# Second feed-forward: 16 of 22 up and gate strip pairs as seven half-size products each

## What was changed

The groups become 6, 8, 8. The first group stays as it was. For the 16 hidden strips of the other two groups, the up and gate strips of one hidden strip form the columns of a 2 by 2 block matrix (input channels halved: up and gate), and the rows form another (input channels halved, tokens halved at 264). The pair is computed as seven products of 4 chunks and 264 columns, three passes each. GpSimd makes four sums of weight blocks for each pair. The rows are multiplied by the norm's weight and by rsq once, during the first down product, and split anew; four sums of row blocks are made by GpSimd then, and split. ScalarE copies partial results between banks and computes the first tap; VectorE adds the halves. Areas of 7 blocks alternate between pairs (in qq and res), and pairs alternate between PSUM banks 0 to 3 and 4 to 7. Rounded weights get three places instead of two. The loops over the strips of groups 1 and 2 are written out.

```diff
-FFN2_GROUPS = (8, 8, 6)
+FFN2_GROUPS = (6, 8, 8)
...
-        wh, wl = sb("wh", [P, 2, KC, P], F32R), sb("wl", [P, 2, KC, P], F32R)
+        wh, wl = sb("wh", [P, 3, KC, P], F32R), sb("wl", [P, 3, KC, P], F32R)
...
 (SyncE)
+            def glu_area(m):
+                q, n0 = glu_pair(m)[:2]
+                if m == 0:
+                    sp.wait_ge(sums_done, 4)
+                elif m == 1:
+                    sp.wait_ge(t_made, T_BEFORE_GLU + 4)
+                    sp.wait_ge(in_ready, X_BEFORE_GLU + KC)
+                else:
+                    sp.wait_ge(lo_done, glu_pair(m - 2)[1] + 2)
+                load_area(q, n0)
...
 (ScalarE)
+            for m in range(GLU_PAIRS):
...
+                glu_hi(m, 2)
+                glu_copy(m, "x", "a", 1)
+                if k:
+                    glu_gelu(m - 1)
+                glu_hi(m, 3)
+                act.wait_ge(st_mm, 5 * q + 2)
+                nc.scalar.activation(e_part, glu_bank(m, "e"), ACT.Copy).then_inc(evicted[0], 1)
+                glu_copy(m, "a", "b", 3)
+                if k:
+                    glu_value_hi(m - 1)
+                if k < n_g - 1:
+                    glu_hi(m + 1, 0)
+                act.wait_ge(st_mm, 5 * q + 4)
+                nc.scalar.activation(tmp[:, m % 2, 0:HALF], glu_bank(m, "x"), ACT.Copy).then_inc(evicted[1], 1)
+                if k < n_g - 1:
+                    glu_hi(m + 1, 1)
...
+                glu_first_tap(m)
...
 (VectorE)
+            for c in range(KC):
+                nc.vector.scalar_tensor_tensor(out=res[:, c, :], in0=res[:, c, :], scalar=wcol("norm_ffn_pre_2", c),
+                                               in1=rsq[:, :], op0=ALU.mult, op1=ALU.mult).then_inc(mix_added, 1)
...
+            for m in range(GLU_PAIRS):
...
+                if k == 0:
+                    glu_lo(m, 1)
+                    glu_lo(m, 0)
+                    tiles_taken(g - 1, FFN2_GROUPS[g - 1])
+                else:
+                    glu_taps(m - 1)
+                glu_lo(m, 2)
+                if k:
+                    glu_values(m - 1)
+                glu_lo(m, 3)
+                if k:
+                    glu_value_lo(m - 1)
+                if k < n_g - 1:
+                    glu_lo(m + 1, 0)
+                dve.wait_ge(st_mm, 5 * q + 5)
+                dve.wait_ge(evicted[0], strips_before(n0 + 2, 0))
+                nc.vector.tensor_tensor(g_part, glu_bank(m, "a"), e_part, ALU.add).then_inc(st_third, 1)
+                dve.wait_ge(mm_done, n0 + 1)
+                nc.vector.tensor_tensor(tmp[:, m % 2, HALF:T], glu_bank(m, "b"), e_part, ALU.add).then_inc(glu_up, 1)
+                if k < n_g - 1:
+                    glu_lo(m + 1, 1)
+                    continue
...
 (TensorE)
+                glu_product(m, "x", 0, 0, x11, first=True).then_inc(st_mm, 1)
...
+                pe.wait_ge(hi_done, n0 + 1)
+                glu_product(m, "e", 1, 0, t1, first=True).then_inc(st_mm, 1)
+                pe.wait_ge(st_copied, 2 * q + 1)
+                glu_product(m, "a", 1, 1, t2).then_inc(st_mm, 1)
+                pe.wait_ge(st_hi, 2 * q + 2)
+                glu_product(m, "x", 2, 0, x21).then_inc(st_mm, 1)
+                pe.wait_ge(st_copied, 2 * q + 2)
+                glu_product(m, "a", 2, 1, t3).then_inc(st_mm, 1)
+                pe.wait_ge(hi_done, n0 + 2)
+                glu_product(m, "b", 3, 1, x22).then_inc(mm_done, 1)
+                pe.wait_ge(st_third, q + 1)
+                glu_product(m, "a", 3, 0, t4).then_inc(mm_done, 1)
...
 (GpSimd)
+            weight_sums(glu_pair(0)[0])
+            pool.wait_ge(mix_added, 2 * KC)
+            b11, b12, b21, b22 = (res[:, c:c + 4, tok] for c in (0, 4) for tok in (slice(0, HALF), slice(HALF, T)))
+            for k, (a, b, needs) in enumerate(((b12, b11, 0), (b22, tg_raw[0], 1), (b22, b12, 0), (b21, tg_raw[1], 2))):
+                if needs:
+                    pool.wait_ge(t_made, T_BEFORE_GLU + needs)
+                nc.gpsimd.tensor_tensor(tg_raw[k], a, b, ALU.subtract).then_inc(t_made, 1)
+            for m in range(1, GLU_PAIRS):
+                weight_sums(glu_pair(m)[0])
```

More of the change, by code:

```diff
@@ L522, in _, with single @@
                     done = n0 // 2 + 1
[L523 to L526, removed]
+            def single(n):
+                sp.wait_ge(lo_done, n - 1)
+                load(n, n % 2)
+            def glu_area(m):
[8 more added lines that the diff above has]
+                load_area(q, n0)
+            B = START["glu0up"]
+            strip_pairs(done, (B + 1) // 2)
+            for n in range(B + 1, START["glu1up"]):
+                single(n)
+                if n == B + 5:
+                    glu_area(0)
+                elif n == START["glu0down"] + 3:
+                    glu_area(1)
+            for g in (1, 2):
+                first = 0 if g == 1 else FFN2_GROUPS[1]
+                for k in range(2, FFN2_GROUPS[g]):
+                    glu_area(first + k)
+                for k in range(FFN2_GROUPS[g]):
+                    single(START[f"glu{g}down"] + k)
+                    if g == 1 and k < 2:
+                        glu_area(FFN2_GROUPS[1] + k)
             for t in range(4):
@@ L1158, in _ @@
             root(two(rsq[:, :]), ps[:, 4:6, 0:HALF], 1.0 / D)
[L1159 to L1191, removed]
@@ L1193, in _ @@
-            for t in (1, 0):
-                if t == 1:
-                    act.wait_ge(banks_opened, 1)
-                else:
[L1197 to L1203, removed]
+            table_set(GELU)
@@ new lines, in glu_strips @@
+            def glu_strips(i):
+                B = START["glu0up"]
+                for j in range(2):
+                    gt, nx = pos(B, 2 * j + 1, i, 4), pos(B, 2 * j + 2, i, 4)
+                    first_tile = isinstance(i, int) and i < 2
+                    if not first_tile or (i == 1 and j == 1):
+                        split_hi(*gt)
+                    if not first_tile or i == 1:
+                        split_hi(*nx)
+                    act.wait_ge(glu_copied, 2 * i + j + 1)
+                    nc.scalar.activation(gate[:, NM:T], hf[:, j, NM:T], ACT.Gelu_apprx_tanh).then_inc(glu_act, 1)
+                    if first_tile and i == 0 and j == 0:
+                        split_hi(*pos(B, 5))
+                    act.wait_ge(evicted[gt[2]], gt[1] + 1)
+                    hi_of(flat(bh[:, bass.ds(2 * i + j, 1), NM:T]), hf[:, j, NM:T])
@@ new lines, in _, with scaled_hi, glu_t_hi @@
+            glu_strips(0)
+            glu_strips(1)
+            with act.Fori(2, FFN2_GROUPS[0] // 2) as i:
+                glu_strips(i)
+            n_hi += FFN2_GROUPS[0]
+            def scaled_hi(c):
+                act.wait_ge(mix_added, KC + c + 1)
+                tok = slice(0, HALF if c < 4 else T)
+                hi_of(xh[:, c, tok], res[:, c, tok])
+            def glu_t_hi(k):
+                act.wait_ge(t_made, T_BEFORE_GLU + k + 1)
+                nc.scalar.activation(tg_parts[0][k], tg_raw[k], ACT.Copy).then_inc(t_hi, 1)
@@ new lines, in _, with glu_hi @@
+            B = START["glu0down"]
+            split_hi(*pos(B, 1))
+            act.wait_ge(mm_done, B)
+            for c in range(2, FFN2_GROUPS[0]):
+                for k in {2: (0, 1, 2, 3), 3: (4, 5, 6, 7)}.get(c, ()):
+                    scaled_hi(k)
+                for k in {5: (0, 1)}.get(c, ()):
+                    glu_t_hi(k)
+                split_hi(*pos(B, c))
+            for k in (2, 3):
+                glu_t_hi(k)
+            n_hi += KC
+            def glu_hi(m, b):
+                q, n0, _, _, k = glu_pair(m)
+                if b < 2:
+                    act.wait_ge(st_in[q % 2][b], 16 * (q // 2) + 16)
+                if b:
+                    act.wait_ge(st_sums, 3 * q + b)
+                if b == 3:
+                    act.wait_ge(st_mm, 5 * q + 1)
+                elif b == 2:
+                    act.wait_ge(mm_done, n0)
+                elif k:
+                    act.wait_ge(st_mm, 5 * q - 2 if b == 0 else 5 * q)
+                elif b == 0:
+                    act.wait_ge(mm_done, n0 - 1)
+                src = st_blocks(q, b)
+                nc.scalar.activation(st_w[0][st_slot(q, b)][:, 0:src.shape[-1]], src, ACT.Copy)\
+                    .then_inc(hi_done if b % 2 else st_hi, 1)
@@ new lines, in seeded @@
+            def seeded(t):
+                nc.scalar.activation(banks(t), by_token(mrg, t), ACT.Copy).then_inc(tile_seeded, 1)
+            for m in range(GLU_PAIRS):
+                q, n0, _, g, k = glu_pair(m)
+                n_g = FFN2_GROUPS[g]
+                p_down = START[f"glu{g}down"]
+                if k == 0:
+                    glu_hi(m, 1)
+                    glu_hi(m, 0)
+                glu_hi(m, 2)
[14 more added lines that the diff above has]
+                    glu_hi(m + 1, 1)
+                else:
+                    n_elsewhere += n_g
+                    split_hi(*pos(p_down, 0))
+                glu_first_tap(m)
```

(180 more changed lines are left out.)

125 lines of the change are left out of this document (93 added, 32 removed).

## The computation

```python
hn = _rmsnorm(h, norm_ffn_pre[l])
up = hn @ w_ffn_up[l]
act = jax.nn.gelu(_causal_dwconv(up, conv_w[l], conv_b[l]), approximate=True)
ffn = (act * (hn @ w_ffn_gate[l])) @ w_ffn_down[l]
h = h + _rmsnorm(ffn, norm_ffn_post[l])
```

## Baseline

| what | before |
| --- | --- |
| median time | 2125.53 us (2125.39 to 2125.63, 3 runs) |
| span of the profiled execution | 2123.7 us |
| TensorE busy | 2111.8 us (99%), 13662 matmuls |
| VectorE busy | 1241.8 us (58%) |
| ScalarE busy | 831.0 us (39%) |
| GpSimd busy | 165.7 us (8%) |
| chain that ended last | PE 94%, DVE 3%, ACT 2% |
| granted TensorE clock | 9 in tenths (full) in all 40 slices |
| VectorE, one operation of 1024, 512, 256 columns, in fp32 | 1.23, 0.69, 0.41 us |
| TensorE, 16 matmuls of 264 columns in an up strip, from their start to the next group's | 1.93 us |
| weight strip of 512 KB, issue to landing | 3.5 us |

### One profiled run, no edit

The page is one execution under the profiler, slowest core; times in us unless marked ns, Lnnn a source line. Parts: engine busy times, 40 slices in busy tenths (PEclk is TensorE's granted clock), DMA queues, the critical chain, the costliest instruction groups (busy, mean ns, idle before and its releaser), DMA issues.

```text
span 2123.7 us, 33898 instructions
## 1 busy us (share of the span) xinstructions
PE 2111.8 (99%) x13662; PEld 1859.1 (88%) x13662; DVE 1241.8 (58%) x1847; ACT 831.0 (39%) x1305; POOL 165.7 (8%) x146
## 2 busy tenths in 40 slices
PE   9999999999999999999999999999999999999998
PEld 8998888788888788898898888999999998889897
DVE  6674444564555555767664666367855567446364
ACT  4333222433444443434434566343424344222233
POOL 0012000030000000232120000022300000000000
PEclk9999999999999999999999999999999999999999
DMA  4343221522222323332322221231133222322322
GB/s 149 109 171 107 85 75 60 198 81 82 73 68 68 106 94 98 107 109 80 109 90 90 88 91 50 90 121 54 58 136 106 90 79 90 99 90 89 99 90 99
DMA packets 53563, 203.36 MB, mean 96 GB/s; under 512 B 6960, under 2 KB 7344, under 8 KB 52288
## 3 DMA queue, kind: packets, MB, share of 16 engines
q1 hardware_dynamic: 49248, 177.56, 26.1%
q10 hardware_dynamic: 3232, 20.80, 2.5%
q0 software_dynamic: 960, 3.24, 0.5%
HBM read 190.96 MB, written 10.62 MB: 95 GB/s over the span
## 4 chain that ended last, share of the span: by engine, by line
PE 94%; DVE 3%; ACT 2%; issue 0%; DMA 0%; DVEq 0%; SPq 0%; ACTq 0%
PE ps L2171 70%; PE ps L2294 7%; PE ps L2770 6%; PE ps L2636 1%; PE ps L2418 1%; PE ps L2443 1%; PE ps L2371 1%; PE ps L2702 1%; PE ps L2542 1%; DVE kk_r L1824 1%; PE ps L2457 1%; ACT kk L963 1%; ACT kk L964 1%; PE ps L2680 0%; PE ps L2523 0%; PE ps L2350 0%
## 5 line engine op out<-in xcount | busy, mean ns | idle before, releaser
L553 ACT ACTIVATE wh<-wraw 128x1024 fp32r<-128x1024 f32 x284 | 300.0, 1056 | 747.6 <-PE ps L2171 632.1
L1231 DVE TENSOR_TENSOR wl<-wraw,wh 128x1024 fp32r<-128x1024 f32 x298 | 366.9, 1232 | 135.8 <-ACT wh L553 131.7
L2171 PE MATMUL ps<-xh,wh 128*128 128x264 f32 (+1 forms) x1800 | 327.6, 327 | 0.5 <-DVE tmp L1264 0.4
L2171 PE MATMUL ps<-xl,wh 128*128 128x264 f32 (+1 forms) x1800 | 321.3, 324 | 0.0
L2171 PE MATMUL ps<-xh,wl 128*128 128x264 f32 (+1 forms) x1800 | 320.8, 323 | 0.0
L2171 PEld LDWEIGHTS ps<-xh,wh 128*128 128x128 f32 x1800 | 264.7, 188 | 31.6 <-issue 2.4
L2171 PEld LDWEIGHTS ps<-xl,wh 128*128 128x128 f32 x1800 | 266.2, 188 | 28.6
L2171 PEld LDWEIGHTS ps<-xh,wl 128*128 128x128 f32 x1800 | 266.1, 188 | 28.4
L2171 PE MATMUL ps<-bh,wh 128*128 128x264 f32 (+1 forms) x1296 | 234.4, 325 | 0.2 <-ACT wh L553 0.2
L2171 PE MATMUL ps<-bl,wh 128*128 128x264 f32 (+1 forms) x1296 | 231.0, 322 | 0.0
L2171 PE MATMUL ps<-bh,wl 128*128 128x264 f32 (+1 forms) x1296 | 230.6, 322 | 0.0
(11 more groups left out here) (532 smaller groups left out, 2779.6 us busy)
## 6 DMA issues: line engine op xcount, KB each, us to landing
wraw<-weights_dram SPq DMA_DIRECT2D x299, 512.0 KB, 3.5
qq<-weights_dram SPq DMA_DIRECT2D x12, 512.0 KB, 4.1
kk<-weights_dram SPq DMA_DIRECT2D x12, 512.0 KB, 4.4
hf<-tables_dram POOLq DMA_DIRECT2D x12, 264.0 KB, 3.0
res<-x_t_dram SPq DMA_DIRECT2D x4, 528.0 KB, 7.1
res<-x_t_dram ACTq DMA_DIRECT2D x1, 2112.0 KB, 9.2
res_dram<-res ACTq DMA_DIRECT2D x1, 2112.0 KB, 6.4
mrg_dram<-mrg ACTq DMA_DIRECT2D x1, 2112.0 KB, 9.0
```

The source lines that it names most:

```text
L553: nc.scalar.activation(wh[:, slot], wraw[:, slot], ACT.Copy).then_inc(hi_done, 1)
L1231: nc.vector.tensor_tensor(wl[:, slot], wraw[:, slot], wh[:, slot].bitcast(F32), ALU.subtract)\
L2171: last = nc.tensor.matmul(o, w[:, slot, c, :], a[:, c, tok], start=(k == 0), stop=(k == len(steps) - 1))
```

## A guess before measuring

TensorE was taken to bound the kernel where the change acts: 2125.5 - 19.7 saved + 1.6 lost in pairs + 1.5 for changes between stages = 2108.9. Predicted 2109 us, 8 times in 10 between 2105 and 2117.

## On the chip

The edit cost 0.88% of the run time.

The changed kernel takes 2144.64 us (median of 4 runs, 2142.99 to 2144.94) against 2125.58 us before. It is slower, at 1.0088 times the time before (95% interval 1.0074 to 1.0103): 19 us lost where some 17 us of gain were forecast.

The account below looks back on a forecast made before the run.

Parts of the forecast that it names:

- sum of the forecast without its allowances: Whole kernel: span of 2123.7 us before less 19.7 us saved, 2104.0 us, without the added 1.6 and 1.5 us.
- TensorE's saving: 16 new pairs: 84 matmuls of 264 columns, 10.15 us against 11.38 us, removing 1.23 us a pair, 19.7 us.
- VectorE's own work: New pairs: low parts 4.4, taps 1.4, values 0.8, value's low part 0.7, half-row additions 0.8; about 8.1 us undisturbed.
- GpSimd's effect on VectorE: New pairs: sums stretch VectorE's work by 1.75 us to 9.9 us against 10.15; 0.1 us lost a pair.
- strongest way to be slower: New pairs: each of four 1.29 us GpSimd sums delays VectorE whole, 13.3 us a pair, 2156 us; slower at all 0.04.
- The first down product: Rescaling and four row sums mostly fit under its 33 us; its end, up/down changes and reopening banks cost perhaps 1.5 us.
- price: Any stage: the time it would take at the pace of the kernel before, with 10.15 us a new pair.

## Afterwards

### Why the prediction was wrong

**The main cause.** The change cost 19 us (2144.6 against 2125.6 us) because VectorE operations with two operands in SBUF and GpSimd operations run one after the other, not side by side. The change gives GpSimd four sums of 512 columns for each of 16 pairs, and VectorE, which sets the pace of the pairs, pays for most of them. With these sums cut to one column and every operation of the other engines kept in size, the kernel took 2121.1 us in place of 2144.6; with GpSimd's four row sums in the first down product cut as well, it took 2111.3 us, which is faster than before (ratio 0.9930). The two cuts together give back 33.3 of the 39.1 us by which the span of the changed kernel exceeds the sum of the forecast without its allowances. With the weight sums short and four additions of nearly the same length (510 columns) put back whose results are not used, it took 2139.4 us. Running them is what costs.

**TensorE's saving: right.** A pair was priced at 84 x 0.121 = 10.15 us against 11.38 us. With GpSimd's weight sums cut to one column the pairs start 10.25 us apart. Even in the changed kernel the groups of four matmuls follow each other at 0.49 us; the rest of a pair is waiting.

**VectorE's own work: right, slightly high.** 8.1 us a pair was the estimate; with the weight sums cut to one column it is 7.7 us (busy 14.97 of 20 us at 10.25 us a pair).

**GpSimd's effect on VectorE: the step that failed.** The prediction took the 1.75 us by which GpSimd's sums stretch VectorE's work in an existing seven-product pair of the first block, added them unchanged (9.9 us of work in 10.15, "nearly full"), and expected 0.1 us lost a pair. The loss was 182.5 / 16 - 10.15 = 1.26 us a pair. Among the later pairs of the first new group VectorE is busy 19.8 of 20 us at 11.6 us a pair, that is 11.5 us, so the effect is 11.5 - 7.7 = 3.8 us, twice the assumed one. The four sums last 4 x 1.29 = 5.2 us undisturbed; VectorE carries 3.8 us of that.

These rows of the kernel before show why the existing pair hid it: a window over one whole pair (us, then TensorE, its loads, VectorE, ScalarE, GpSimd, clock, DMA share, GB/s), and the timeline around the last of its four sums.

```profile
1081.25:1091.30 10.05, 10.05 (x87) 10.05 (x86) 8.47 (x8) 4.35 (x6) 7.38 (x4) 1.00 0.00 1
...
1087.90 1.74 POOL L2862 TENSOR_TENSOR kk<-kk 128x512 f32<-128x512 f32 x1
1088.41 0.41 DVE L1693 TENSOR_TENSOR res<-ps,res 128x256 f32<-128x256 f32 x1
...
1089.77 1.23 DVE L1314 TENSOR_TENSOR xrows_r<-kk,vt_r 128x1024 fp32r<-128x1024 f32 x1 [0.62 <-ACT vt_r L620]
```

The window from which the forecast read 8.30 us ends and begins inside pairs and leaves out the first sum; over the whole pair it is 8.47 us, where the same operations undisturbed are about 6.6 us: an effect of 1.9 us. The last sum, up to 1089.64, runs beside additions that read PSUM at their usual 0.41 us and then beside a stretch in which VectorE is idle, so it costs VectorE nothing. Two estimates from the rows: in this pair VectorE spends 4.4 us of 10.05 on operations with two SBUF operands, which leaves 5.7 us free for 5.2 us of sums. In a new pair it is 6.5 us (7.7 us of work less 0.42 + 0.42 + 0.40 = 1.2 us that read PSUM), which leaves 3.8 of 10.25 us for the same 5.2 us. So most of a sum meets an operation there. In the changed kernel two taps that meet sums take 3.47 us in place of 1.53, while the half-row sums that read PSUM stay at 0.42 us. The pairs came to 182.5 us in place of 162.4, which is 20.1 us and more than the whole forecast gain of 19.7.

The prediction had named the right mechanism as its strongest way to be slower (each of the four sums delays VectorE whole), gave slower only a chance of 0.04 in all, and priced it at 13.3 us a pair and 2156 us. That was too high: it started from 8.1 us in place of 7.7 and charged all 5.2 us, while the 1.2 us in which VectorE reads PSUM cost nothing; 7.7 + 5.2 - 1.2 is 11.7 us, near the 11.6 us a pair of the later pairs.

The Trainium skill, page "SBUF — State Buffer", section "Who interferes with whom", says that a VectorE instruction with two SBUF inputs contends with a GpSimd instruction that reads SBUF, that with at most one SBUF input, outside VectorE's two-port modes, there is no contention, and that the shared port pair is an exclusive lock; of the two-port modes it says that whoever issues first gets the pair for its whole instruction. The traces agree, and show the last point for operations with two SBUF inputs too: low parts of 0.43 us that finish one per GpSimd operation of 2.5 us, taps with two SBUF operands stretched as just said, and 0.42 us unchanged for the sums that read PSUM.

**The first down product: missed.** The forecast let the rescaling of the rows and GpSimd's four row sums fit under the first down product, "mostly", and allowed 1.5 us for all changes between stages. Measured are 10.1 us over price here and 5.9 us in the second down product. The forecast gave no term to the length of one GpSimd operation. A row sum of 1056 columns holds off each waiting VectorE operation for up to 2.5 us, so five VectorE operations in a row were done only when all four sums were, 11.6 us in place of 2.6, and the fifth was the weight strip's low part, which TensorE needed: 7.7 us idle. With each row sum made as four additions of 264 columns alone, the kernel took 2146.3 us, since a wait of 8.7 us for a weight strip, whose load stood behind another in SyncE's queue, took the place of the first; with that other load moved back as well, 1.7 us of idle time were left and the kernel took 2135.4 us; with the load moved alone, 2142.5 us. The rescaling itself did fit: with the sums cut to one column this down product took 34.0 us against a price of 33.2. In the second down product the excess is gone too (44.3 us) once the weight sums are cut; in the changed kernel TensorE waits 1.8 us there for the low part of a weight strip, which takes 2.30 us beside these sums in place of 1.23.

**The clock: not foreseen.** Behind some of its waits TensorE ran on the lower of its two levels (1.2 in place of 2.4 GHz). Behind the 7.7 us wait two groups of four 512-column matmuls were followed by the next 1.87 and 1.71 us later where 0.93 is the rule, 1.7 us more, and the granted clock of the 10 us window from 1830 is 0.68. Two waits of 1.8 and 0.7 us at the start of the second down product were followed by groups of 1.84, 1.71 and 1.71 us, 2.5 us more, at half the full clock:

```profile
1957.00:1963.00 6.00, 5.74 (x14) 4.51 (x15) 0.74 (x2) 0.81 (x2) 0.85 (x1) 0.50 0.16 63
```

The Trainium skill, page "TensorE: Matmul & The Clock Gate", Part 1, says that the clock is set by how busy TensorE has been recently; the rows agree.

**What is left.** With weight sums and row sums both cut to one column, the span is 2109.8 us, 5.8 us over the sum without allowances (2104.0), where the forecast allowed 3.1. The new pairs take 4.1 us more than their price: 2.1 us are a wait behind the last pair for ScalarE's reseeding of the banks, and each pair is 0.1 us longer than priced. The first down product adds 0.8 us and the stretch from the third down product to the end 1.0 us. The cause of these smaller parts stays open.

### What to carry to other kernels

Before work goes to GpSimd, add it to VectorE's time: undisturbed GpSimd time that meets VectorE operations with two SBUF operands counts for both, and the fuller VectorE is, the larger the part that meets. An existing stage gives the size only if VectorE is as full there. Where both must run, keep single GpSimd operations short beside VectorE work that something waits for, and look what else in a queue stands behind a load that waits for their result.

### What the runs showed of the hardware beyond that

The exclusion is by whole operations in both directions, as this timeline of a new pair shows:

```profile
1907.79 1.98 DVE L1473 TENSOR_TENSOR wl<-qq,wh 128x1024 fp32r<-128x1024 f32 x1
1909.69 1.78 DVE L1400 TENSOR_TENSOR bl<-hf,bh 128x512 fp32r<-128x512 f32 x1
...
1908.65 2.27 POOL L3175 TENSOR_TENSOR res<-res 128x512 f32<-128x512 f32 x1
1910.87 1.74 POOL L3177 TENSOR_TENSOR res<-res 128x512 f32<-128x512 f32 x1
```

VectorE's first operation ends at 1909.77, GpSimd's at 1910.92, VectorE's next at 1911.47 and GpSimd's next at 1912.61: the gaps between these ends are 1.15, 0.55 and 1.14 us, each a little below what the operation takes alone (1.29, 0.69, 1.29 us). So the two take turns, and a sum of 512 columns that takes 1.29 us alone lasts up to 2.3 us.

Shortening GpSimd's operations without lessening the work took four VectorE low parts from 8.21 to 3.16 us, but made the row sums themselves end at 1841 in place of 1835.4 us. Part of that is the price of shorter operations: the last row sum in quarters takes 2.86 us with VectorE idle beside it, where a whole one takes 2.5 us. The rest is time given to VectorE.
